# Adding alpha times x2 on VectorE instead of with a scaled identity on TensorE, in the last stage of a decoder trunk

**Trace summary.** One profiled execution on the slowest core, in us unless ns is written; L12 is line 12 of the kernel. 1 busy time (PEld: TensorE's weight loads), 2 busy tenths in 40 slices (PEclk: granted clock), 3 DMA queues, 4 the chain that ended last, 5 costly groups with the idle time before them and its releaser, 6 DMA issues. The chain is left out here.

```text
span 1783.6 us, 25717 instructions
## 1 busy us (share of the span) xinstructions
PE 1581.5 (89%) x10205; PEld 1211.8 (68%) x10206; DVE 933.1 (52%) x1420; ACT 554.4 (31%) x805; POOL 273.8 (15%) x211
## 2 busy tenths in 40 slices
PE   3999998889997499969989999998379999999987
PEld 3898775565653499858747656786267777777753
DVE  7099992433431655565403211355475558555847
ACT  4120141322324111121102201211065548545743
POOL 4344321000001100002264000022000000000021
PEclk9999998999998799989989999999579999999999
DMA  6211103000000000042158110121366669666985
GB/s 239 74 60 47 47 25 121 10 1 1 1 1 15 1 3 3 3 189 83 69 174 282 47 64 7 48 82 71 153 246 255 254 248 395 254 248 254 389 324 193
DMA packets 40383, 222.01 MB, mean 124 GB/s; under 512 B 6640, under 2 KB 9456, under 8 KB 31600
## 3 DMA queue, kind: packets, MB, share of 16 engines
q1 hardware_dynamic: 23456, 161.25, 23.8%
q0 software_dynamic: 9648, 33.75, 5.4%
q10 hardware_dynamic: 7200, 25.86, 3.7%
HBM read 183.10 MB, written 37.75 MB: 124 GB/s over the span
## 5 line engine op out<-in xcount | busy, mean ns | idle before, releaser
L2185 PE MATMUL ps<-ex_w_hi,ex_x_hi 128*128 128x512 f32 x352 | 140.7, 400 | 4.0 <-DVE ex_x_lo L2129 4.0
L2185 PE MATMUL ps<-ex_w_lo,ex_x_hi 128*128 128x512 f32 x352 | 140.3, 399 | 0.0
L2185 PE MATMUL ps<-ex_w_hi,ex_x_lo 128*128 128x512 f32 x352 | 140.2, 398 | 0.0
L73 POOL TENSOR_TENSOR o_y<-o_z,o_gb 128x1024 f32<-128x1024 f32 x16 | 48.0, 3002 | 541.3 <-DVE o_z L67 541.3
L464 PE MATMUL ps<-x_hi,w_hi 128*128 128x512 f32 x288 | 116.4, 404 | 0.0
L464 PE MATMUL ps<-x_lo,w_hi 128*128 128x512 f32 x288 | 114.9, 399 | 0.0
L464 PE MATMUL ps<-x_hi,w_lo 128*128 128x512 f32 x288 | 114.9, 399 | 0.0
L1769 PE MATMUL ps<-actT,xa_wq 128*128 128x512 f32 x256 | 110.5, 592 | 0.0
L300 DVE SCALAR_TENSOR_TENSOR head<-actT,conv_w,head 128x1024 f32<-128x1024 f32 x60 | 102.5, 1748 | 1.1
L1769 PEld LDWEIGHTS ps<-actT,xa_wq 128*128 128x128 f32 x256 | 48.7, 190 | 59.5 <-issue 59.3
L1707 DVE COPY xa_qT<-ps 128x1024 f32<-128x1024 f32 x4 | 4.9, 1224 | 156.4 <-PE ps L1769 156.4
(11 more groups left out here) (444 smaller groups left out, 3601.5 us busy)
## 6 DMA issues: line engine op xcount, KB each, us to landing
w_gate<-in_moe_wg SPq DMA_DIRECT2D x16, 2048.0 KB, 8.7
w_up<-in_moe_wu SPq DMA_DIRECT2D x16, 2048.0 KB, 10.8
w_down<-in_moe_wd SPq DMA_DIRECT2D x16, 2048.0 KB, 12.2
y_dram<-ex_y ACTq DMA_DIRECT2D x23, 512.0 KB, 10.6
w_raw<-in_w_t SPq DMA_DIRECT2D x22, 512.0 KB, 3.5
y_dram<-xa_zero_row POOLq DMA_DIRECT2D x17, 512.0 KB, 16.1
o_res<-x_dram SPq DMA_DIRECT2D x16, 512.0 KB, 3.2
x_dram<-o_y ACTq DMA_DIRECT2D x16, 512.0 KB, 3.0
```

What stands on the lines that cost most here:

```text
L73: nc.gpsimd.tensor_tensor(y, z, bias, ALU.add).then_inc(done, 1)
L2185: mm = nc.tensor.matmul(ps[:, bank, :], left[:, k, :], right, start=k == z == 0, stop=k == KT - 1 and z == 2)
```

**Old kernel.**

| | us |
|---|---|
| time, median of 3 runs | 1787.56 (1785.23 to 1787.95) |
| profiled execution, its own time | 1785.35 |
| its span | 1783.6 |
| TensorE busy | 1581.5 (89%) |
| VectorE busy | 933.1 (52%) |
| ScalarE busy | 554.4 (31%) |
| GpSimd busy | 273.8 (15%) |

**Reference program.**

```python
D_MODEL, SEQ, DEPTH, TOP_K, LN_EPS = 1024, 1024, 1, 2, 1e-5
ALPHA = (2 * DEPTH) ** 0.25

def layer_norm(x, g, b, eps=LN_EPS):
    xf = x.astype(jnp.float32)
    mu = xf.mean(-1, keepdims=True)
    var = jnp.square(xf - mu).mean(-1, keepdims=True)
    return ((xf - mu) * lax.rsqrt(var + eps)).astype(x.dtype) * g + b

# x <- LayerNorm(alpha * x + f(x)) after every sub-layer; for the last one f(x)
# is, for each token, gate0 * (row of its first expert) + gate1 * (row of its second).
```

**Patch.** TensorE's two products of `keep` and `x2` for each tile are left out, and the first product with a gate starts the sum. VectorE forms `z = ALPHA * x2 + ps` in one operation from SBUF and PSUM into `o` and measures `z` there; ScalarE normalises `o` in place. TensorE may fill a PSUM buffer again once that addition is done (`added`), where it waited for ScalarE's normalisation. The wait for the store that used the same `o` buffer moves from ScalarE to VectorE, and so does the wait for `x2`.

```diff
-        keep = sb("keep", [P, P])
...
-            nc.scalar.activation(keep[:, :], M.ident, ACT.Copy, scale=ALPHA).then_inc(keep_made, 1)
             weights(0)
...
                 act.wait_ge(shift, t + 1)
-                if t >= 3:
-                    act.wait_ge(o_out[t % 3], 16 * (t // 3))
-                nc.scalar.activation(o[:, t % 3, :], ps[:, 2 * (t % 4):2 * (t % 4) + 2, :].rearrange("p b n -> p (b n)"),
-                                     ACT.Identity, scale=st[:, 15:16], bias=st[:, 12:13]).then_inc(normed, 1)
+                nc.scalar.activation(o[:, t % 3, :], o[:, t % 3, :], ACT.Identity, scale=st[:, 15:16], bias=st[:, 12:13]).then_inc(normed, 1)
...
             def measure(t):
                 st = stat[:, t % 2, :]
+                z = o[:, t % 3, :]
+                if t >= 3:
+                    dve.wait_ge(o_out[t % 3], 16 * (t // 3))
                 dve.wait_ge(mixed, t + 1)
+                nc.vector.scalar_tensor_tensor(out=z, in0=x2[:, t, :], scalar=ALPHA,
+                                               in1=ps[:, 2 * (t % 4):2 * (t % 4) + 2, :].rearrange("p b n -> p (b n)"),
+                                               op0=ALU.mult, op1=ALU.add).then_inc(added, 1)
+                dve.wait_ge(added, t + 1)
                 for n in range(2):
-                    nc.vector.bn_stats(st[:, 6 * n:6 * n + 6], ps[:, 2 * (t % 4) + n, :]).then_inc(stats, 1)
+                    nc.vector.bn_stats(st[:, 6 * n:6 * n + 6], z[:, n * HALF:(n + 1) * HALF]).then_inc(stats, 1)
...
+            dve.wait_ge(x2_in, 16 * TT)
             measure(0)
...
-            pe.wait_ge(keep_made, 1)
             for t in range(TT):
                 if t >= 4:
-                    pe.wait_ge(normed, t - 3)
-                if t == 0:
-                    pe.wait_ge(x2_in, 16 * TT)
-                for n in range(2):
-                    nc.tensor.matmul(ps[:, 2 * (t % 4) + n, :], keep[:, :], x2[:, t, n * HALF:(n + 1) * HALF], start=True, stop=False)
+                    pe.wait_ge(added, t - 3)
                 pe.wait_ge(diag_made, 2 * t + 2)
                 for y, landed, m in ((ya, a_in, 0), (yb, b_in, 1)):
                     pe.wait_ge(landed[t % NB], 16 * (t // NB) + 16)
                     for n in range(2):
                         mm = nc.tensor.matmul(ps[:, 2 * (t % 4) + n, :], diag[:, t % 2, m, :], y[:, t % NB, n * HALF:(n + 1) * HALF],
-                                              start=False, stop=m == 1)
+                                              start=m == 0, stop=m == 1)
                 mm.then_inc(mixed, 1)
```

More of the change, by code:

```diff
@@ L2233, in stage_combine @@
         diag = sb("diag", [P, 2, 2, P])
-        keep = sb("keep", [P, P])
         gb, stat = sb("gb", [P, 2, D]), sb("stat", [P, 2, 16])
         gb_in, a_in, b_in, o_out = s("gb_in"), *([s(f"{n}{j}") for j in range(m)] for n, m in (("a_in", NB), ("b_in", NB), ("o_out", 3)))
-        keep_made, diag_made, mixed, stats, var_ready, std_ready, inv, shift, normed, gained, biased = (
-            s(n) for n in "keep_made diag_made mixed stats var_ready std_ready inv shift normed gained biased".split())
+        diag_made, mixed, added, stats, var_ready, std_ready, inv, shift, normed, gained, biased = (
+            s(n) for n in "diag_made mixed added stats var_ready std_ready inv shift normed gained biased".split())
         block = ctx.enter_context(nc.Block())
```

**After the run.** The kernel needs nearly the same time, 0.27% more.

| | before | after |
|---|---|---|
| time, median of 9 runs each | 1785.84 us (1782.06 to 1787.95) | 1790.42 us (1786.57 to 1793.70) |
| ratio | | 1.0027, 95% interval 1.0014 to 1.0039 |
| profiled execution, its own time | 1785.35 us | 1790.42 us |
| its span | 1783.6 us | 1788.1 us |

What follows compares the result with a forecast made beforehand. VectorE was to become the last stage's bottleneck: 3.48 + 35.7 + 1.25 = 40.43 us against 36.05, about +4.4 us, plus 0.6 for tile 0's slow clock, giving 1792.6 us, range 1789.5 to 1798.

Steps and rivals of the forecast that it cites:

- TensorE was the bottleneck and VectorE close behind it: Last stage, before the change: TensorE needs 5.15 us a tile, VectorE 4.70 us, leaving VectorE 0.45 us to spare.
- The price of the addition: VectorE's new operation in the last stage: 1.221 us as in an earlier stage, 1.25 us with the wait on its result.
- The period: Last stage after the change: VectorE's work per tile, 4.70 + 1.25 = 5.95 us, against TensorE's old 5.15.
- Six full cycles follow: Last stage: after tiles 0 and 1 are measured back to back (3.48 us), six periods of 5.95 us, 35.7 us.
- Tile 0's products at half clock: Start of the last stage: all eight products at half clock would take 1.5 us more; 0.6 us of it counted.
- The forecast's way to no slowdown: Last stage: tile 0's products at full clock, 3.43 us not 5.37, leaving +2.5 us: 1790.0 us; within 0.2% given 0.19.
- the gaps would not keep TensorE at half clock: Last stage: half clock throughout would mean 6.9 us a tile and an end some 15 us later; held unlikely.
- The total: Whole kernel: 1792.6 us predicted, range 1789.5 to 1798, from about +4.4 us for VectorE and 0.6 for tile 0.
- the loss is over 0.2%: Whole kernel: slower by over 0.2%, given a chance of 0.78.

**Why the prediction was right, and which terms were off.**

**The main cause.** VectorE had 0.45 us to spare in a period of 5.15 us a tile, and the change gave it 1.25 us more: an addition of 1.216 us and the wait on it. It became the bottleneck of the last stage, with a period of 5.87 us. Two runs that each did one half of the change show it. With the addition on VectorE and TensorE's products with x2 kept, the kernel took 1792.68 us against 1786.54 before, slower by 0.29% (interval 0.17 to 0.41%), where the full change cost 0.27%. With the products gone and no addition, so that x2 was left out of the sum, it took 1781.82 us, faster by 0.27% (interval 0.13 to 0.41%), at a period of 4.62 us. So relieving TensorE is worth 4.7 us by itself, and the operation put on VectorE costs more than that: from VectorE's first operation to the last tile's statistics the changed kernel took 41.52 us and the one without x2 31.12, 10.4 us more. Of these 8 x 1.25 = 10.0 are the additions of the eight tiles, and 0.4 the difference of two waits for TensorE (1.49 and 1.12 us). VectorE's other operations did not get slower: one half of the statistics took 685 ns (690 before), the gain 1216 (1214) and the bias 1224 (1224).

**That TensorE was the bottleneck and VectorE close behind it** was right: 5.15 against 4.70 us a tile, and the chain of waits moved from one to the other.

**The price of the addition**, taken from the same form in an earlier stage (1.221 us), was right: 1.216 us. By the Trainium skill, "VectorE: DVE Perf Modes", section on the TRN2 errata, a float32 `tensor_tensor` of N elements takes (N + 151) / 0.96 ns, an estimate of 1224 ns for 1024; the trace agrees for the gain and the bias (1216 and 1224 ns), and the three-operand form with one side in PSUM costs the same here.

**The period was put at 5.95 us and measured 5.87.** The bias was counted to its end, but the next operation starts 1.14 us after the bias does and not 1.22: an operation that needs nothing of the bias overlaps it by about 0.08 us. Over six periods that is 0.5 us too much. By the same count VectorE's old work is 4.62 us a tile and not 4.70, which is the period measured without x2.

**"Six full cycles follow", with no wait for TensorE between them,** missed one in the changed kernel's trace. ScalarE makes the gate diagonals of tile 2 only after normalising tile 0. That now has the addition ahead of it, and TensorE, without the products with x2, comes to tile 2 some 3.4 us sooner (2 x 1.72). TensorE waited 2.15 us for the diagonals and then ran four products mostly at half clock (granted clock 0.55; 3.51 us where 1.88 is usual), and VectorE idled 1.49 us. The 2.15 us alone would not have held VectorE up, by an estimate from the same trace: at full clock the tile's products, begun at 1741.91, take 3.43 us and end at 1745.3, and VectorE was not free before 1745.8, 1.14 us after its bias began at 1744.63. By this estimate it was the slow clock that VectorE waited for. With all diagonals made at the start of the stage both were gone: TensorE had no pause there and ran at a granted clock of 1.00, VectorE did not wait, and the first addition to the last statistics took 39.87 us in place of 41.52 (36.05 in the kernel before). This is the largest of the terms that were off in that trace: 1.65 us, where nothing had been counted. With 0.5 us too much for the periods and 0.6 too little for tile 0 it explains why the stage was 6.6 us longer where 5.0 us had been summed.

**Tile 0's products at half clock** were given 0.6 us for having no work of TensorE ahead of them, and in the changed kernel's trace they took 1.0 us more than before (6.38 us against 5.37; with what lies ahead of them VectorE started 1.2 us later in the stage). But in the kernel with early diagonals, which had no earlier work for TensorE either, they took 5.37 us. The loss at the first products of the stage is thus no steady cost; what one trace shows of it is partly chance. By the Trainium skill, "TensorE: Matmul & The Clock Gate", section "What's actually happening", the engine starts at half rate after idling, activity releases it, and the number of slow products varies from run to run; the traces are in line with that, one of each kernel, with 5.12 us (diagonals early, and some products with x2 put in at the start of the stage), 5.37, 5.49 (without x2) and 6.38 for the same eight products. The forecast's way to no slowdown, these products at full clock from the start (3.43 us), stands in none of the traces.

**That the gaps would not keep TensorE at half clock** was right: its granted clock was 1.00 from 1765 to 1775 us of the changed kernel's span, with 3.3 to 3.7 us of work in each 5. It did fall in places (0.72 from 1740 to 1745, 0.73 from 1760 to 1765) and behind tile 0 cost time only at tile 2, since later tiles were mixed well ahead of VectorE.

**The total** was forecast at 1792.6 us, +5.0 us on the 1787.56 us known then (3 runs), and measured at 1790.42 us, +4.6 us on 1785.84 (9 runs). The close fit is partly luck: in the one pair of traces the stage grew by 6.6 us, 1.6 more than summed, and single runs of the changed kernel lie 7 us apart. The interval of the ratio holds anything from +2.5 to +7.0 us, so the medians alone do not say whether the wait at tile 2 is paid in every run: the kernel with early diagonals had a median of 1789.99 us, not told apart from 1790.42. Against the 31 later runs of the kernel before (1786.54 us) the changed kernel's median is 3.9 us more, close to the 3.8 us that the stage lost without that wait, a hint that the traced run was dearer than most; no second trace of the changed kernel shows it. Nor does the interval, 0.14 to 0.39%, settle that the loss is over 0.2%, as was forecast at 0.78. Why the clock fell at tile 2 is open as well. Pauses of TensorE of 0.86 us (in the kernel without x2) and of 2.12 us (later in the changed kernel) were followed by products at full clock; of two pauses of 2.19 us in the changed kernel, one was followed by a tile at about half clock (granted clock 0.53 and 0.57 from 1759.2 to 1763.0) and the other by one at full clock.

**What to carry to other kernels.**

Moving work from the bottleneck to a neighbour pays only up to the neighbour's slack in that stage, not in the kernel as a whole: VectorE was busy for 52% of the span, and had 0.45 us of 5.15 to spare where the work was put. Take the slack from one period of the timeline, and price the moved operation by its like elsewhere in the same trace. Then follow what else hangs on the slower engine, here the diagonals that ScalarE makes in program order behind a result of VectorE, for that is where further waits appear.

**What the runs showed of the hardware that was not expected.**

A store of 512 KB to the output landed in 2.6 us as a rule (the median of the eight in each of the six traces), but those issued while gathers were in flight mostly took longer. The longest took 4.2 us in the kernel before, 5.8 in the changed kernel, 5.7 without x2, 4.8 with diagonals early, 6.0 with diagonals early and early products, and 6.8 with the products kept. With three output buffers and a period of 5.87 us that is where such a store begins to hold VectorE up: by 1.0 us at 6.8 us, by 0.2 at 6.0, and by 0.04 at 5.8.

On VectorE the start-to-start time of two 1024-element operations of which the second needs nothing of the first was 1.14 us, below the 1.22 us that each took, while an operation that waits for the one before starts 1.25 us after it.
